# Scores of a differential attention taken over 32 partitions of each map, the two maps issued in turn, and the masked copies of the queries dropped

## The chip, the core and the metric

The kernel runs on one core of a Trainium2 chip. The metric is the device time of one execution in microseconds (us). TensorE (PE, with its weight loads as PEld) does the matrix products, VectorE (DVE) and ScalarE (ACT) work on what it leaves in PSUM, GpSimd (POOL) and SyncE (SP) mostly start transfers. PSUM is used here as four slots of 128 partitions by 1024 fp32 numbers, two banks each. TensorE has two clock levels, 1.2 and 2.4 GHz; the profile calls the granted one PEclk, as 0.50 and 1.00.

## What is computed

Two layers of a hybrid backbone over 256 context and 512 latent tokens, width 1024, all in fp32. Each layer runs three groups of heads side by side (a state space model, a differential attention, a latent attention) and then a mixture of 16 experts. Only the differential attention is touched. It has 4 heads; a head has two maps, each with its own queries and keys of 32 features, and one set of values of 64 features:

```
s1 = q1 . k1 * 32**-0.5        s2 = q2 . k2 * 32**-0.5      (per head, all keys)
map = softmax(s1) - lam * softmax(s2)
o   = rmsnorm(map @ v) * subln_w * (1 - lambda_init)
```

Latent queries read all 768 tokens, context queries the 256 of the context. In layer 0 both kinds of queries are computed, in layer 1 only the latent ones.

## The kernel before

Each engine has its own program, and the programs are held together by semaphores; the order on each engine is written out by hand. Weights come through a ring of four buffers of 2 MB that SyncE refills when TensorE has let one go.

**Queries and keys.** `QK` holds four blocks of 128 partitions by 768 tokens: block 0 has the queries of heads 0 and 1, block 1 those of heads 2 and 3, blocks 2 and 3 the keys in the same arrangement. Within a block, partitions 0 to 31 are map 0 of the even head, 32 to 63 its map 1, 64 to 95 and 96 to 127 the two maps of the odd head. ACT copies the four blocks out of PSUM (L862), DVE rotates their latent part (L1261 to L1266).

**Split copies.** A score product of one map must see 32 of these partitions alone. For that, `split_queries` (L863) makes for every head and map a copy of the whole query block in `QS`, multiplied by a column of ones and zeros (`K_MAP`), so that all partitions of other maps are zero. The copies of heads 0 and 1 are made ahead of the stage; those of head 2 and of head 3 are made in the middle of it, after the exponentials of the first unit of head 1 and of head 2 (`after_exps`, L869). `QS` holds four copies in turn, and TensorE waits for `q_split` before the first score of a head and map (L1884).

**The stage.** A unit is one head and one tile of 128 queries: 24 units in layer 0 (6 tiles a head, 2 of them context), 16 in layer 1. TensorE runs, for unit u, `scores(u+1)`, then the transposes of unit u (L1740), then `values(u-1)` (L1766). Scores of a map are one product per span of keys: for a latent tile 512 and then 256 keys, for a context tile 256 (`spans`, L121); map 0 is done before map 1. Every fp32 product is two records of the trace, each with its weight load. DVE takes the row maximum of each map (L1181), ACT the exponential with its row sum (L833), DVE forms the difference of the maps (`diff_weigh`: L1272, L1274, L1278), TensorE transposes it, ACT copies the transposes to SBUF (L739), TensorE multiplies them with the values, and DVE scales the result (L1282).

**Slots.** By `att_job` (L159) every kind of product has one PSUM slot of its own in the steady part: map 0, map 1, transposes, values. So the scores of map m of unit u+1 wait until ACT has taken the exponential of map m of unit u out of the same slot (`J.empty`, L1751), each map for itself.

The same function `attention` (L1743) serves the latent attention later in the layer, with one map (`maps` is 1). After the differential stage TensorE goes on with the products of the latent attention's inputs (`token_major`, L1732) and then waits for a block of modulation weights that SyncE can fetch only when those products are over.

Of the kernel before, what the change touches and what calls it, by code (L numbers as in the profile page):

```python
# [17 lines left out]
ACT = mybir.ActivationFunctionType  # L18
# [4 lines left out]
P = 128  # L23
# [4 lines left out]
TOK = CTX + SEQ  # L28
# [7 lines left out]
DH, DQ, DV = 4, 32, 64  # L36
# [22 lines left out]
K_MAP = K_EPS + 1  # L59
# [61 lines left out]
def spans(t):  # L121

    return ((0, CTX),) if t < CT else ((0, 512), (512, TOK))
# [7 lines left out]
def n_keys(t):  # L131
    return (CT if t < CT else NT) * P
# [26 lines left out]
def att_job(base, maps, n, u, kind, m=0):  # L159


    def start(i):
        return base + maps + i * (maps + 1) + max(0, i - 1)
    if kind == "score":
        return base + m if u == 0 else start(u - 1) + m
    if kind == "turn":
        return start(u) + (maps if u + 1 < n else 0)
    return base + n * (maps + 2) - 1 if u == n - 1 else att_job(base, maps, n, u + 1, "turn") + 1
# [128 lines left out]
def build(nc, T, out):  # L297
    JOB = JOBS
    with ExitStack() as ctx:
# [3 lines left out]
        def sem(name):  # L303
# [4 lines left out]
        K = sb("const", K_END)  # L308
# [28 lines left out]
        J = Slots(ps, [sem(f"ps_full{i}") for i in range(NSLOT)], [sem(f"ps_free{i}") for i in range(NSLOT)],  # L337
                  (s_load, 16 * N_FIRST))
        dve_step, act_step = sem("dve_step"), sem("act_step")
        dve_ph, act_ph, pool_ph = sem("dve_phase"), sem("act_phase"), sem("pool_phase")  # L340
        S = {n: sem(n) for n in [
            "silu_ready", "mod_rows", "xn_ready", "h_ready", "lam_dots", "lam_exps", "qk_roped", "q_split",
            "negmax", "prob_ready", "o_ss", "o_rstd", "lat_ss", "lat_rstd", "lat_scaled", "kr_ready", "kr_all",
            "q_roped", "conv_mid", "xbc_ready", "dt_exp", "dt_w", "dt_ln", "neg_a", "la_ready",
            "dt_neg", "turned_cums", "spread_cums", "decayed",
# [21 lines left out]
        def ar(at, n):  # L367
            assert at + n <= arena_cols, (at, n)
            return A[:, at:at + n]

        def view(ap, **kw):
            (k, n), = kw.items()
            return ap.rearrange(f"p ({k} n) -> p {k} n", **{k: n})
# [13 lines left out]
        QK = view(ar(a1, 4 * TOK), m=4)  # L387
        V = view(ar(a1 + 4 * TOK, NT * 256), t=NT)
        a2 = a1 + 4 * TOK + NT * 256
        rope_t = [ar(a2 + i * SEQ, SEQ) for i in range(2)]  # L390
        PD = [[ar(a2 + (2 * i + m) * TOK, TOK) for m in range(2)] for i in range(2)]
        PT_d = [ar(a2 + (4 + i) * TOK, TOK) for i in range(2)]
        QS = view(ar(a2 + 6 * TOK, 4 * TOK), m=4)
        osq = ar(a1, NT * 256)

        QT, KT = view(ar(a1, MH * TOK), h=MH), view(ar(a1 + MH * TOK, MH * TOK), h=MH)
# [318 lines left out]
        def _(act):  # L715
            a = Tally()
# [100 lines left out]
                        ins = modulate(hT[:, k, c0:c1], hT[:, k, c0:c1], k, s)  # L817
                ins.then_inc(S["h_ready"], 1)

            def softmax(l, heads, base, maps, P_of, PT_of, after_exps=None):  # L820

                units = [(h, t) for h in range(heads) for t in query_tiles(l)]
                n = len(units)
                for i in range(n + 1):
                    if i < n:
                        nk = n_keys(units[i][1])
                        if i >= 2:
                            act.wait_ge(*J.filled(att_job(base, maps, n, i - 2, "turn")))
                        for m in range(maps):
                            j = att_job(base, maps, n, i, "score", m)  # L830
                            act.wait_ge(*a.next(S["negmax"]))
                            c = 2 * (i % 2) + m
                            act.activation(P_of[i % 2][m][:, 0:nk], J.tile(j)[:, 0:nk], ACT.Exp,  # L833
                                           bias=nmax[:, c:c + 1], accum_out=esum[:, c:c + 1]).then_inc(*J.free(j))
                        if after_exps:
                            after_exps(i)
                    if i >= 1:
                        u = i - 1
                        nk = n_keys(units[u][1])
                        if u >= 2:  # L840
                            act.wait_ge(*J.filled(att_job(base, maps, n, u - 2, "value")))
                        j = att_job(base, maps, n, u, "turn")
                        copy_out(PT_of[u % 2][:, 0:nk], J.tile(j)[:, 0:nk], j)

            for l in range(DEPTH):
                def jb(n):
                    return JOB[l, n]
                rw, pc, q = row_l[l], par_l[l], query_tiles(l)
                nq = len(q)
# [9 lines left out]
                tq = q[0] * P  # L859
                for m in range(4):  # L860
                    c = tq if m < 2 else 0
                    copy_out(QK[:, m, c:TOK], J.tile(jb("qk") + m)[:, c:TOK], jb("qk") + m, scale=DQ ** -0.5 if m < 2 else 1.0)  # L862
                def split_queries(h):  # L863
                    for m in range(2):
                        i = 2 * (h % 2) + m
                        act.activation(QS[:, i, tq:TOK], QK[:, h // 2, tq:TOK], ACT.Copy,
                                       scale=K[:, K_MAP + i:K_MAP + i + 1]).then_inc(S["q_split"], 1)

                def after_exps(i):  # L869

                    h = i // nq
                    if i % nq == 0 and 1 <= h < DH - 1:
                        split_queries(h + 1)

                act.wait_ge(*a.next(S["qk_roped"]))
                split_queries(0)
                split_queries(1)
                for i, (t0, n) in enumerate(((0, 4), (4, 2))):
                    copy_out(V[:, t0:t0 + n, :].rearrange("p t n -> p (t n)"), J.tile(jb("v") + i)[:, 0:256 * n], jb("v") + i)
                act.wait_ge(*a.next(S["qk_roped"], 3))  # L880
                softmax(l, DH, jb("datt"), 2, PD, PT_d, after_exps)
                act.wait_ge(*a.next(S["o_ss"]))
                rsqrt(rstd[:, 4 * q[0]:4 * NT], ssum[:, 4 * q[0]:4 * NT], DV, S["o_rstd"])
                phase()
# [2 lines left out]
                for i in range(3):  # L887
                    j = jb("mla") + i
# [5 lines left out]
                for i in range(3):  # L894
                    j = jb("mlaT") + i
                    act.wait_ge(*J.filled(j))
                    v4 = J.tile(j)[:, :].rearrange("p (b q n) -> p b q n", b=2, q=4)
                    for s, (dst, r0, r1, col) in enumerate(((cq0, 0, P, R_QN), (cq1, 0, MQL - P, R_QN + 1),
                                                            (ckv, 0, P, R_KVN), (KT[:, 0, :], MN, MQK, None))):
                        ins = act.activation(dst[r0:r1, i * 256:i * 256 + 256].rearrange("p (b n) -> p b n", b=2),  # L900
                                             v4[r0:r1, :, s, :], ACT.Copy,
                                             scale=1.0 if col is None else pc[r0:r1, col:col + 1])
# [23 lines left out]
                for m in range(CONV_T + 1):  # L926
                    if m < CONV_T:
                        j = jb("xbc") + m
                        act.wait_ge(*J.filled(j))
                        act.activation(XB[:, m, :], J.tile(j)[:, 0:TOK], ACT.Identity, bias=pc[:, R_CB + m:R_CB + m + 1],  # L930
                                       scale=pc[:, R_CW + CONV_T + m:R_CW + CONV_T + m + 1]).then_inc(S["conv_mid"], 1)
# [8 lines left out]
                for g in range(SG):  # L940
                    r = slice(g * SN, (g + 1) * SN)
                    ins = act.activation(ET[r, 0:48].rearrange("p (a n) -> p a n", n=HPG),
                                         TOT[r, :].rearrange("p (a g n) -> p a g n", g=SG, n=HPG)[:, :, g, :], ACT.Exp)
# [757 lines left out]
        def _(pe):  # L1701
# [41 lines left out]
            def attention(l, heads, base, maps, score, P_of, PT_of, v_of):  # L1743
                units = [(h, t) for h in range(heads) for t in query_tiles(l)]
                n = len(units)

                def scores(u):
                    h, t = units[u]
                    for m in range(maps):
                        j = att_job(base, maps, n, u, "score", m)  # L1750
                        pe.wait_ge(*J.empty(j))  # L1751
                        o = J.tile(j)
                        for c0, c1 in spans(t):
                            lhs, rhs = score(h, m, t, c0, c1)
                            ins = mm(o[:, c0:c1], lhs, rhs, start=True, stop=True)  # L1755
                        ins.then_inc(*J.fill(j))

                def values(u):
                    h, t = units[u]
                    pe.wait_ge(*J.freed(att_job(base, maps, n, u, "turn")))  # L1760
                    j = att_job(base, maps, n, u, "value")
                    pe.wait_ge(*J.empty(j))
                    o = J.tile(j)
                    nk = n_keys(t) // P
                    for k in range(nk):
                        ins = mm(o[:, 0:64], PT_of[u % 2][:, k * P:(k + 1) * P], v_of(h, k), start=k == 0, stop=k == nk - 1)  # L1766
                    ins.then_inc(*J.fill(j))

                scores(0)
                for u in range(n):  # L1770
                    if u + 1 < n:
                        scores(u + 1)
                    pe.wait_ge(*w_.next(S["prob_ready"]))
                    turn_tile(att_job(base, maps, n, u, "turn"), lambda k: P_of[u % 2][0][:, k * P:(k + 1) * P],
                              n_keys(units[u][1]) // P)
                    if u:
                        values(u - 1)
                values(n - 1)
# [75 lines left out]
            for l in range(DEPTH):  # L1854
                def jb(n):
                    return JOB[l, n]
# [23 lines left out]
                pe.wait_ge(*J.freed(jb("v") + 1))  # L1880

                def diff_score(h, m, t, c0, c1):
                    if t == q[0] and c0 == 0:
                        pe.wait_ge(*w_.next(S["q_split"]))  # L1884
                    return QS[:, 2 * (h % 2) + m, t * P:(t + 1) * P], QK[:, 2 + h // 2, c0:c1]

                attention(l, DH, jb("datt"), 2, diff_score, PD, PT_d, lambda h, k: V[:, k, h * DV:(h + 1) * DV])

# [455 lines left out]
```

## Time and profile before

| what | value |
|---|---|
| median of 3 runs | 2383.15 us (2360.4 to 2384.03) |
| time of the profiled execution | 2385.03 us |
| its span, first to last instruction | 2383.2 us |
| mean granted clock of TensorE | 0.919 |
| differential stage of layer 0, first score to the next stage's product | 119.9 to 225.4 us |
| differential stage of layer 1 | 1360.1 to 1440.8 us |
| TensorE busy | 2078.7 us (87%) |

The profile is one execution. Its page gives busy times, a strip of 40 slices of the span, the chain of work that ended last, and groups of instructions by line. Beside the page, the trace was asked for the chain of waits and for the instructions of some stretches in order of time, and for busy times with the granted clock in stretches. A line is that of the helper in the kernel that issues the instruction, so a line such as L1740 serves several stages.

### The profile page before, as it was taken

The numbers are of one execution on the slowest core, as the hardware profiler recorded it, in microseconds if no ns is written. First come the engines' busy times: TensorE is split into PE (matmuls) and PEld (weight loads), VectorE is DVE, ScalarE is ACT, GpSimd is POOL, SyncE is SP. The second block draws the span as 40 slices with busy tenths as digits, with TensorE's granted clock in tenths as the row PEclk, the third lists the DMA queues.
The fourth block names the chain that finished last, engine by engine and source line by source line (L and its number), as shares of the span: only waits on it lengthen the run. The fifth ranks groups of instructions, "written<-read, shape, count | busy, mean of one in ns | idle before, by whom it ended". The sixth has DMA issues, their size and how long they took to land.

```text
span 2383.2 us, 25446 instructions
## 1 busy us (share of the span) xinstructions
PE 2078.7 (87%) x10774; PEld 1033.7 (43%) x10774; DVE 602.1 (25%) x1099; ACT 519.9 (22%) x1001; POOL 205.8 (9%) x219
## 2 busy tenths in 40 slices
PE   4989999998959999999997999999976777777876
PEld 2666456644433333333334676466533222222322
DVE  2165142244231111111104272332444100000002
ACT  4153243253310000000005161341422000000002
POOL 1200000021000111111111000000200100000000
PEclk9999889998979999999997998799978888889897
DMA  9410403102057999999997202231114899999997
GB/s 336 136 36 1 177 1 124 71 1 89 36 205 279 396 395 394 403 395 395 396 379 253 71 1 98 79 110 57 41 67 158 315 402 405 402 402 402 401 402 264
DMA packets 165953, 534.52 MB, mean 224 GB/s; under 512 B 10184, under 2 KB 18738, under 8 KB 165842
## 3 DMA queue, kind: packets, MB, share of 16 engines
q1 hardware_dynamic: 147792, 487.39, 52.6%
q0 software_dynamic: 16384, 40.21, 6.0%
q10 hardware_dynamic: 1666, 5.31, 0.6%
q8 instruction: 86, 1.41, 0.2%
q14 instruction: 25, 0.20, 0.0%
HBM read 507.72 MB, written 25.17 MB: 224 GB/s over the span
## 4 chain that ended last, share of the span: by engine, by line
PE 71%; DMA 16%; DVE 6%; ACT 4%; issue 2%; SPq 0%; ACTq 0%; POOL 0%; DVEq 0%; POOLq 0%
PE ps L2224 16%; PE ps L1723 9%; DMA ring<-in_w_up 8%; DMA arena<-in_w_up 6%; PE ps L2152 6%; PE ps L2278 5%; PE ps L2233 5%; PE ps L1755 4%; PE ps L1732 4%; PE ps L1766 3%; PE ps L1740 3%; PE ps L2287 2%; PE ps L2047 2%; DMA ring<-in_ada_w 1%; PE ps L1788 1%
## 5 line engine op out<-in xcount | busy, mean ns | idle before, releaser
L2224 PE MATMUL ps<-ring,arena 128*64 128x512 f32 x1184 | 286.8, 638 | 54.4 <-DMA ring<-in_w_up 42.5
L2224 PE MATMUL ps<-arena 128*64 128x512 f32 x864 | 212.1, 644 | 45.9 <-DMA arena<-in_w_up 33.1
L1723 PE MATMUL ps<-arena,ring 128*128 128x256 f32 (+1 forms) x640 | 204.5, 482 | 8.9 <-ACT arena L787 5.9
L2224 PEld LDWEIGHTS ps<-ring,arena 128*64 128x64 f32 x1184 | 93.3, 146 | 233.3 <-issue 233.3
L1723 PEld LDWEIGHTS ps<-arena,ring 128*128 128x128 f32 x640 | 123.2, 193 | 88.9 <-issue 70.4
L1755 PE MATMUL ps<-arena 128*128 128x256 f32 (+3 forms) x432 | 151.6, 485 | 7.9 <-ACT arena L833 4.4
L2224 PEld LDWEIGHTS ps<-arena 128*64 128x64 f32 x864 | 68.6, 148 | 178.5 <-issue 178.5
L739 ACT ACTIVATE arena<-ps 128x768 f32<-128x768 f32 (+7 forms) x134 | 99.5, 746 | 205.1 <-PE ps L1723 74.2
L2152 PE MATMUL ps<-ring,arena 128*128 128x512 f32 x320 | 139.6, 594 | 0.9 <-DVE arena L1530 0.9
L1644 DVE TENSOR_TENSOR arena<-arena,ps 128x512 f32<-128x512 f32 x32 | 22.0, 688 | 463.4 <-ACT arena L1083 463.4
L2278 PE MATMUL ps<-ring,arena 128*64 128x512 f32 x608 | 136.6, 594 | 2.1 <-ACT arena L1097 1.4
L630 POOL DMA_INDIRECT expert_sums<-arena,small x32 | 52.4, 1639 | 866.4 <-ACT arena L1090 806.8
L833 ACT ACTIVATE arena<-ps,nmax 128x768 f32<-128x768 f32 (+1 forms) x120 | 97.2, 813 | 131.9 <-DVE nmax L1181 120.9
L1083 ACT ACTIVATE arena<-ps 128x512 f32<-128x512 f32 x32 | 19.1, 597 | 450.6 <-PE ps L2224 450.6
L1181 DVE TENSOR_REDUCE nmax<-ps 128x1 f32<-128x768 f32 (+1 forms) x120 | 98.5, 846 | 69.2 <-PE ps L1755 69.2
L1732 PE MATMUL ps<-ring,arena 128*128 128x256 f32 (+1 forms) x384 | 106.3, 440 | 0.0
L1766 PE MATMUL ps<-arena 128*128 128x64 f32 x832 | 106.1, 278 | 0.0
L1740 PE MATMUL ps<-const,arena 128*128 128x128 f32 x624 | 88.3, 281 | 19.7 <-DVE arena L1278 10.7
L1766 PEld LDWEIGHTS ps<-arena 128*128 128x128 f32 x832 | 103.8, 200 | 0.0
L1755 PEld LDWEIGHTS ps<-arena 128*128 128x128 f32 (+1 forms) x432 | 75.8, 190 | 59.6 <-issue 51.0
L2278 PE MATMUL ps<-arena 128*64 128x512 f32 x416 | 93.6, 594 | 0.0
L2152 PEld LDWEIGHTS ps<-ring,arena 128*128 128x128 f32 x320 | 60.0, 190 | 73.9 <-issue 72.5
(298 smaller groups left out, 2192.0 us busy)
## 6 DMA issues: line engine op xcount, KB each, us to landing
ring<-in_w_up SPq DMA_DIRECT2D x38, 2048.0 KB, 17.3
ring<-in_w_down SPq DMA_DIRECT2D x38, 2048.0 KB, 24.1
ring<-in_w_gate SPq DMA_DIRECT2D x36, 2048.0 KB, 23.2
arena<-in_w_gate SPq DMA_DIRECT2D x28, 2048.0 KB, 22.8
arena<-in_w_up SPq DMA_DIRECT2D x26, 2048.0 KB, 17.0
arena<-in_w_down SPq DMA_DIRECT2D x26, 2048.0 KB, 24.6
ring<-in_ada_w SPq DMA_DIRECT2D x24, 2048.0 KB, 13.9
ring<-in_w_in SPq DMA_DIRECT2D x6, 2048.0 KB, 8.1
```

Of the source, the lines that this page charges most:

```text
L739: act.activation(dst, src, func, scale=scale).then_inc(*J.free(j))
L833: act.activation(P_of[i % 2][m][:, 0:nk], J.tile(j)[:, 0:nk], ACT.Exp, bias=nmax[:, c:c + 1], accum_out=esum[:, c:c + 1]).then_inc(*J.free(j))
L1181: dve.tensor_reduce(nmax[:, c:c + 1], J.tile(j)[:, 0:nk], AX_X, ALU.max, negate=True).then_inc(S["negmax"], 1)
L1723: ins = mm(o[0:n, c0:c1], w[:, k, col:col + n], hT[:, k, c0:c1], start=k == 0, stop=k == KD - 1)
L1732: ins = mm(o[:, i * stride:i * stride + n], hT[:, k, t * P:(t + 1) * P], w[:, k, :], start=k == 0, stop=k == KD - 1)
L1740: ins = pe.transpose(o[:, k * P:(k + 1) * P], src(k), ident)
L1755: ins = mm(o[:, c0:c1], lhs, rhs, start=True, stop=True)
L1766: ins = mm(o[:, 0:64], PT_of[u % 2][:, k * P:(k + 1) * P], v_of(h, k), start=k == 0, stop=k == nk - 1)
L2152: ins = mm(o[:, hf * 512:(hf + 1) * 512], mixT[i % 2][:, k, :], wo[hf][:, k, :], start=k == 0, stop=k == KD - 1)
L2224: ins = mm(ps[0][hf * 64:hf * 64 + 64, col:col + 512], xl[e % 2][:, at:at + CAP_L], w[:, c, hf * 512:hf * 512 + 512], start=b + c == 0, st ...
L2233: ins = mm(ps[1][32 * i:32 * i + 32, 0:512], xc[e % 2][:, at:at + CAP_C], w[:, c, hf * 512:hf * 512 + 512], start=b + c == 0, stop=b * c == 3)
L2278: ins = mm(ps[1][hf * 64:hf * 64 + 64, 512:1024], hT_l[e % 2][:, at:at + CAP_L], w[:, c, hf * 512:hf * 512 + 512], start=b + c == 0, stop= ...
```

## The change

The split copies are no longer made, nor waited for. A score product takes the 32 partitions of its map from `QK` directly, for the queries (its weights) and the keys (its moving operand), so it uses 32 rows of TensorE's array in place of 128. Both slots are waited for before the first product, and the two maps are issued in turn, span by span. The latent attention takes the same path with one map, where nothing changes.

```diff
-        QS = view(ar(a2 + 6 * TOK, 4 * TOK), m=4)
...
-            def softmax(l, heads, base, maps, P_of, PT_of, after_exps=None):
+            def softmax(l, heads, base, maps, P_of, PT_of):
...
-                        if after_exps:
-                            after_exps(i)
...
-                def split_queries(h):
-                    for m in range(2):
-                        i = 2 * (h % 2) + m
-                        act.activation(QS[:, i, tq:TOK], QK[:, h // 2, tq:TOK], ACT.Copy,
-                                       scale=K[:, K_MAP + i:K_MAP + i + 1]).then_inc(S["q_split"], 1)
-
-                def after_exps(i):
-
-                    h = i // nq
-                    if i % nq == 0 and 1 <= h < DH - 1:
-                        split_queries(h + 1)
-
-                act.wait_ge(*a.next(S["qk_roped"]))
-                split_queries(0)
-                split_queries(1)
...
-                act.wait_ge(*a.next(S["qk_roped"], 3))
-                softmax(l, DH, jb("datt"), 2, PD, PT_d, after_exps)
+                softmax(l, DH, jb("datt"), 2, PD, PT_d)
...
                 def scores(u):
                     h, t = units[u]
-                    for m in range(maps):
-                        j = att_job(base, maps, n, u, "score", m)
+                    jobs = [att_job(base, maps, n, u, "score", m) for m in range(maps)]
+                    for j in jobs:
                         pe.wait_ge(*J.empty(j))
-                        o = J.tile(j)
-                        for c0, c1 in spans(t):
+                    for c0, c1 in spans(t):
+                        for m, j in enumerate(jobs):
                             lhs, rhs = score(h, m, t, c0, c1)
-                            ins = mm(o[:, c0:c1], lhs, rhs, start=True, stop=True)
-                        ins.then_inc(*J.fill(j))
+                            ins = mm(J.tile(j)[:, c0:c1], lhs, rhs, start=True, stop=True)
+                            if c1 == n_keys(t):
+                                ins.then_inc(*J.fill(j))
...
                 def diff_score(h, m, t, c0, c1):
-                    if t == q[0] and c0 == 0:
-                        pe.wait_ge(*w_.next(S["q_split"]))
-                    return QS[:, 2 * (h % 2) + m, t * P:(t + 1) * P], QK[:, 2 + h // 2, c0:c1]
+                    r = slice(DQ * (2 * (h % 2) + m), DQ * (2 * (h % 2) + m + 1))
+                    return QK[r, h // 2, t * P:(t + 1) * P], QK[r, 2 + h // 2, c0:c1]
```

## Rows read from the trace of the kernel before

**Rows 1.** The page: the chain that ended last, share of the span by engine.

```profile
PE 71%; DMA 16%; DVE 6%; ACT 4%; issue 2%; SPq 0%; ACTq 0%; POOL 0%; DVEq 0%; POOLq 0%
```

**Rows 2.** Chain of waits, layer 1's stage: start us, us, what (xcount of records).

```profile
1373.04 2.64 PE ps L1755 x8
1375.68 0.66 PE ps L1740 x6
1376.33 1.29 PE ps L1766 x12
...
1427.97 2.63 PE ps L1755 x8
```

**Rows 3.** Chain of waits, layer 0's stage and behind it.

```profile
145.25 1.65 ACT arena L866 x2
...
170.40 1.65 ACT arena L866 x2
...
225.36 32.12 PE ps L1732 x96
257.49 7.86 DMA ring<-in_ada_w
```

**Rows 4.** Instructions in order of time, one step of layer 0: start us, us, instruction.

```profile
130.41 1.82 DVE L1181 TENSOR_REDUCE nmax<-ps 128x1 f32<-128x768 f32 x2
...
131.46 0.90 ACT L833 ACTIVATE arena<-ps,nmax 128x768 f32<-128x768 f32 x1 [2.25 <-DVE nmax L1181]
...
132.35 0.89 ACT L833 ACTIVATE arena<-ps,nmax 128x768 f32<-128x768 f32 x1
...
132.50 2.85 PE L1755 MATMUL ps<-arena 128*128 128x512 f32 x8 [0.50 <-ACT arena L833]
...
133.42 0.17 DVE L1272 RECIPROCAL rcol<-esum 128x2 f32<-128x2 f32 x1 [1.00 <-ACT arena L833]
...
134.81 1.82 DVE L1181 TENSOR_REDUCE nmax<-ps 128x1 f32<-128x768 f32 x2
```

**Rows 5.** TensorE in order of time, state space stage: whole array, four 32-row groups, two 64-row groups.

```profile
486.24 3.70 PE L2047 MATMUL ps<-ring,arena 128*128 128x512 f32 x8
489.87 1.14 PE L2034 MATMUL ps<-resid 32*128 32x512 f32 x8
...
514.63 0.70 PE L2073 MATMUL ps<-arena,resid 64*128 64x256 f32 x4 [0.47 <-DVE arena L1471]
```

**Rows 6.** Stretches: A:B us and length, busy us (records) by engine, PEclk, DMA share, GB/s.

```profile
119.90:216.30 96.40, 85.62 (x459) 61.92 (x460) 66.80 (x138) 52.56 (x119) 0.00 (x0) 1.00 0.06 23
...
226.60:230.00 3.40, 3.40 (x7) 1.91 (x6) 2.73 (x3) 0.63 (x3) 0.00 (x0) 0.50 0.00 0
230.00:257.40 27.40, 27.40 (x90) 16.54 (x89) 2.00 (x7) 1.69 (x4) 0.00 (x0) 1.00 0.00 1
...
299.70:308.40 8.70, 8.70 (x12) 1.58 (x12) 6.50 (x8) 0.81 (x1) 3.31 (x4) 0.50 0.00 0
...
567.90:571.30 3.40, 1.43 (x11) 0.85 (x10) 3.33 (x6) 3.17 (x9) 0.00 (x0) 1.00 1.02 419
...
571.30:578.10 6.80, 4.08 (x5) 1.80 (x6) 5.68 (x8) 5.01 (x18) 0.00 (x0) 0.50 0.11 43
```

**Rows 7.** TensorE in order of time: 64-row matmuls of the state space stages.

```profile
568.78 1.14 PE L2073 MATMUL ps<-arena,resid 64*128 64x256 f32 x8 [0.58 <-DVE arena L1469]
...
1746.33 2.08 PE L2073 MATMUL ps<-arena,resid 64*128 64x256 f32 x8 [2.50 <-DVE arena L1469]
```

**Rows 8.** Chain of waits, pieces that ran at PEclk 0.50.

```profile
299.71 8.66 PE ps L1929 x10
...
1434.54 1.22 PE ps L1740 x6
1435.76 5.01 PE ps L1766 x24
...
1496.65 1.10 PE ps L1917 x2
```

More of the change, by code:

```diff
@@ L341, in build @@
         S = {n: sem(n) for n in [
-            "silu_ready", "mod_rows", "xn_ready", "h_ready", "lam_dots", "lam_exps", "qk_roped", "q_split",
+            "silu_ready", "mod_rows", "xn_ready", "h_ready", "lam_dots", "lam_exps", "qk_roped",
             "negmax", "prob_ready", "o_ss", "o_rstd", "lat_ss", "lat_rstd", "lat_scaled", "kr_ready", "kr_all",
```

## Prediction

> **What bounds the kernel now.** The page first: TensorE is busy 87% of the span and carries 71% of the chain that ended last [rows 1], so a step off its chain is worth nothing by itself. The change touches two stretches of 105.5 and 80.7 us; of them I read the chain of waits, then the instructions in order of time.
>
> In layer 1 the chain is TensorE alone: scores 2.64, transposes 0.66, values 1.29 [rows 2]. Thirteen of these steps lie between the first and the last such row, (1427.97 - 1373.04) / 12 = 4.58 us each. The split copies do not show: they are hidden.
>
> In layer 0 a step can close a loop that leaves TensorE out [rows 4]: maximum of map 0 at 130.41, exponentials at 131.46 and 132.35, the difference of the maps from 133.42, maximum again at 134.81. So DVE and ACT alone need 4.40 us for a latent unit, only 0.18 under TensorE's 4.58. There the copies do show: 1.65 us of ACT in the middle of the chain, twice, 25.15 us apart [rows 3]. That distance is one head's period: four latent and two context steps.
>
> **The change, part by part.**
>
> *Copies.* Eight in each layer go. The four ahead of the stage lie beside TensorE's products: 0. In layer 0 the two pairs on the chain are worth 0 to 1.65 each, as the ACT copy and the transposes behind them may then wait for DVE; I take 0.8 each, -1.6. In layer 1 they lie beside a full TensorE chain: 0 (if TensorE became short there, ACT's copies would already be gone).
>
> *Semaphores.* The waits on `q_split` cost nothing now, as the copies are made a head ahead. No transfer is added, removed or moved past another, and POOL and SP have no instruction in the diff. Behind layer 0's stage the next product (32.12 us) and the wait for modulation weights (7.86 us) move with its end [rows 3], because that transfer starts when the product is over: a gain or a loss here goes to the end of the kernel.
>
> *Score products side by side.* No row before has two 32-row groups, used twice in turn. Nearest are four groups of 32 rows: eight records of 512 columns in 1.14 us, where eight of the whole array take 3.70; and two groups of 64 rows, four records of 256 columns in 0.70 [rows 5]. So groups do run beside each other. Bounds for a latent unit's eight records: together, 1.14 + 2 x 0.22 for the 256-column records = 1.57 (a 512-column record takes 8.66 / 10 = 0.87 at half the clock [rows 8], so 0.43 at the full one, and 0.22 with half the columns); one after another, 2.85 as now [rows 4]. I take 1.57, as every record of another group in rows 5 overlaps.
>
> *The wait for both slots.* Now map 0 starts when the first exponential is out (132.50, beside the second one). After, it starts after the second: 132.35 + 0.89 + 0.15 = 133.39. Queued behind this wait on TensorE are the transposes, but these need the difference of the maps, which ends later still. With 1.57 both maps are ready at 134.96 and DVE's maximum starts at 135.00 in place of 134.81. The loop becomes 4.40 + 0.19 = 4.59 us: the same as TensorE's 4.58. **So at 2.4 GHz the shorter products buy nothing**: DVE and ACT need the time that TensorE gives back. Sum at this clock: -1.6 for the copies, and +0.19 on the few steps of layer 0 that ran in 4.40 (at most one in three of 16, +1.0).
>
> *The clock.* This is what decides. Through the 96.4 us of layer 0's stage TensorE is granted 1.00 [rows 6]. It falls elsewhere, though TensorE is not left alone: in the stretch at 567.9 us it did 1.43 us of work, 1.14 of it 64-row matmuls [rows 6, 7], and right behind it was granted 0.50 for 6.80 us. At 1746.33 the same kind of matmul runs for 2.08 us in place of 1.14 [rows 7], at the low clock, and does not lift it. Nor do 32x32 matmuls: for 8.70 us TensorE was busy without a break on ten of them, all at 0.50 [rows 6, 8]. What lifts it is the whole array without a pause: at 226.6 us 3.4 us of L1732's, then 1.00 for the next 27.4 us [rows 6]. So in these rows work on a part of the array does not hold the clock as whole-array work does. The change turns the longest piece of each step, 2.64 of 4.58 us of whole-array matmuls, into 1.57 on a quarter or a half of it, and leaves about 4.59 - 1.57 - 0.66 - 1.29 = 1.07 us idle. At the start of each stage, and in layer 0's context units, there is little but such scores between the waits. I expect the clock to fall there, and nothing later in the stage to lift it, since no step is whole-array work without a pause.
>
> The Trainium skill ("TensorE: Matmul & The Clock Gate", "Why this matters for your kernels") says that the clock is kept by leaving no long idle gap between bursts. By that rule it would stay up here, where the gap is about one microsecond, and the sum would be rival B's. I go by rows 6 and 7, where the clock fell and stayed down among short matmuls on part of the array.
>
> *A step at 1.2 GHz.* Transposes 1.22; values 5.01 for 24 records, so 2.50 for 12; a 512-column record 8.66 / 10 = 0.87, a 256-column one 0.43 to 0.55 [rows 8]. Scores: 2 x 0.87 + 2 x 0.43 + 0.3 for filling and draining (1.14 - 2 x 0.43) = 2.9. Sum 6.6 us; from 6.3 (no drain) to 7.0 (0.55 and a drain on each side). The DVE and ACT loop would be 133.39 + 2.9 + 0.04 - 130.41 = 5.9: below it, so TensorE bounds.
> Layer 1: 16 x (6.6 - 4.58) = +32, less 3 because its last transposes and values, 1.22 and 5.01, ran at 0.50 already: **+29** (+24 to +36).
> Layer 0: a head's work on TensorE is 4 x 2.9 + 2 x 1.2 for scores, 28 x 0.20 for transposes, 56 x 0.21 for values: 31. Of its 25.15 us before, about 22 were TensorE work (4 x 2.64 + 2 x 1.1 for scores, 28 x 0.11 and 56 x 0.108 by rows 2); the other 3 are waits at context units, which mostly stay. So 34.5 (31 to 37.5), +9.3 a head, x 4 = +37, less 3 for its tail, which was as slow: **+34** (+20 to +46). The copies are in this.
> Sum +63; with the two changes per step between 32 and 128 rows, which rows 5 show small but not free, I take +65 (+44 to +82).
>
> **Base.** The sum is made against the profiled execution, 2385.03 us, of which 2383.2 is span; it lies 1.9 above the median, 2383.15. 2385 + 65 = **2450**.
>
> **Rivals.**
> A, my forecast: the clock falls at the start of both stages and stays down: 2450 (2429 to 2467). Chance 0.65.
> B, the clock stays: one mechanism, TensorE's grant through both stages. For it: context units of layer 0 already have pauses and kept 1.00. Against it: rows 6 and 7. It decides at the first steps of each stage. Price -1.6 + 1.0 and little else: 2384 (2378 to 2390), not slower. Chance 0.15.
> C, the clock comes and goes, or only one stage loses it: 32-row matmuls count for more than I read, so the denser latent steps lift it. Between a few slow steps and one whole stage, +10 to +40: 2395 to 2425. Chance 0.16.
> D, the two maps do not run side by side, so the change does not do what it says. For it: a group is used a second time behind the other, which no row shows. Then map 0 is full after about 2.4 us: 133.39 + 2.4 + 0.04 = 135.83 against 134.81, +1.0 a step, 32 latent steps, +32 - 1.6: 2415 at the high clock. Chance 0.04.
>
> **Numbers.** Within 1% (2361 to 2409; about what a measurement of this kernel can tell from no change, as its three runs lie 1% apart): B's 0.15 less 0.01, and a third of C: 0.19. Faster by more than 1%: even without any wait for the copies B gives some 5 us; 0.02. Slower: the rest, 0.79. The range leaves out most of B and the outer ends of A: 2392 to 2470. A's own is 2429 to 2467.
>
> **What would show it.** Clock: PEclk of both stages near 0.50, and transposes of a latent unit 1.2 us in place of 0.66; if near 1.00, A falls. Overlap: L1755's eight records in about 1.6 us at 1.00 or 2.9 at 0.50; more than 4 at 0.50 speaks for D. Wait: scores start behind the second exponential of the unit before. Step: 6.3 to 7.0 us, the chain again TensorE alone; steps of 4.6 with TensorE idle about 1 us in each would be B. Copies: no L866 on ACT. Behind the stage: L1732's 32 us and the transfer's 8 us as before. I would be wrong above all if the transposes and values of the steps, which stay whole-array work, keep the clock where it is.

## The result, and the profile after

The changed kernel takes 2455.49 us (median of five runs, 2440.32 to 2460.21); the kernel before takes 2383.15. The ratio is 1.029, with a 95% interval from 1.025 to 1.033: slower. Ratios, here and below, are of executions within 1.5% of the quickest of their kernel. The execution profiled for the page is the quickest of the five, 2440.32 us with a span of 2438.5; the other four lie between 2452.77 and 2460.21. A second trace of the same kernel (the last experiment) is of a 2457.78 us execution, and both are used below.

First the page of the kernel after: its chain by engine, the clock in 40 slices, and the score records (out<-in, rows, tile, count, then busy us and mean ns of one).

```profile
PEclk9955799998978999999998956699979798898897
PE 72%; DMA 15%; DVE 7%; ACT 4%; issue 2%; SPq 0%; ACTq 0%; POOL 0%; DVEq 0%; POOLq 0%
L1736 PE MATMUL ps<-arena 32*128 32x256 f32 (+3 forms) x432 | 153.6, 721 | 15.6 <-ACT arena L832 12.0
```

By the shares TensorE seems as it was [rows 1]. But the clock's third and fourth slices (122 to 244 us) stand at 5, and so does the twenty-fourth (1402 to 1463 us), inside layer 1's stage. The score records now have 32 rows.

Then windows of the kernel after, cut where the clock changes: A:B and length, busy us (records) of PE, PEld, DVE, ACT and POOL, PEclk, DMA share, GB/s. They answer to [rows 6] and, for layer 1, to the window of the kernel before that follows them.

```profile
117.60:121.50 3.90, 1.57 (x10) 0.96 (x10) 2.18 (x7) 1.21 (x5) 0.00 (x0) 1.00 0.89 300
121.60:264.50 142.90, 126.80 (x486) 93.25 (x487) 67.89 (x137) 50.64 (x116) 0.00 (x0) 0.50 0.02 7
...
1384.40:1391.20 6.80, 3.47 (x22) 2.27 (x22) 3.90 (x6) 1.87 (x4) 0.00 (x0) 1.00 0.90 308
1391.40:1496.00 104.60, 101.52 (x396) 76.34 (x395) 51.70 (x89) 39.41 (x76) 0.00 (x0) 0.50 0.00 1
```

```profile
1360.00:1431.50 71.50, 69.48 (x379) 51.15 (x379) 52.52 (x90) 41.11 (x79) 0.00 (x0) 1.00 0.09 30
```

In both stages the clock is 1.00 (2.4 GHz) for the first few microseconds and 0.50 (1.2 GHz) to the end. In layer 1 TensorE is busy 101.52 of 104.60 us and yet isn't lifted. Where the kernel before ran 96.4 us of layer 0 at 1.00 with pauses of 11 us in all [rows 6], and 71.5 us of layer 1 with pauses of 2, the kernel after runs everything but the first 4 and 7 us at half speed.

The chain of waits of the kernel after, in layer 1's stage (start us, us, engine and line):

```profile
1395.49 1.47 PE ps L1721 x6
1396.96 2.45 PE ps L1748 x12
1399.42 2.86 PE ps L1736 x8
...
1480.86 2.86 PE ps L1736 x8
...
1491.18 5.01 PE ps L1748 x24
1496.19 31.97 PE ps L1713 x96
```

It is TensorE alone, as in [rows 2], but a step takes (1480.86 - 1399.42) / 12 = 6.79 us in place of 4.58: 2.86 for scores, 1.47 for transposes, 2.45 for values. In layer 0 the score rows at 170.21, 206.39 and 242.56 put a head's period at 36.2 us, where it was 25.15 [rows 3].

The balance, in us, from the first score record of a stage to the first record of L1713 (L1732 before):

| stretch | before | after | second trace of after |
|---|---|---|---|
| layer 0's stage | 105.25 | 146.89 | 146.90 |
| from its end to the first score of the latent attention | 94.03 | 80.11 | 93.46 |
| layer 1's stage | 80.51 | 111.54 | 111.53 |
| end of the execution against before (span) | | +55.3 | +72.8 |

The two stages lost 41.6 and 31.0 us in both traces. The start of layer 0's stage is 2.3 earlier; that much comes and goes by itself, as two kernels of the experiments that are alike up to there start it at 118.3 and 123.3. What makes the profiled execution the quickest lies elsewhere, in 14 us that came back behind layer 0, in products that the change doesn't touch. Windows of before, then of after, of the latent attention's first query and rotation products:

```profile
275.30:319.20 43.90, 42.97 (x71) 12.71 (x71) 11.34 (x15) 7.96 (x10) 3.31 (x4) 0.58 0.26 96
```

```profile
314.00:344.60 30.60, 29.13 (x70) 9.70 (x70) 11.34 (x15) 7.95 (x10) 3.31 (x4) 0.89 0.38 140
```

Some seventy records, the same in both, cost 43.9 us at a clock of 0.58 and 30.6 at 0.89. In the second trace the low clock is there again, and the 13 us with it. So the change costs 70 to 73 us, and one execution in five shows 15 less.

### The profile page after: what moved, and what is told of

Read it like the earlier page. It is cut to its first block, busy times and chain, and to the rows that moved or that the text cites. A ratio compares the mean times of both kernels' runs of the same rounds, so it can differ in the third digit from the quotient of the medians.

```text
span 2438.5 us, 25452 instructions
## 1 busy us (share of the span) xinstructions
PE 2127.5 (87%) x10774; PEld 1077.5 (44%) x10774; DVE 604.5 (25%) x1099; ACT 507.9 (21%) x985; POOL 205.9 (8%) x219
## 4 chain that ended last, share of the span: by engine, by line
PE 72%; DMA 15%; DVE 7%; ACT 4%; issue 2%; SPq 0%; ACTq 0%; POOL 0%; DVEq 0%; POOLq 0%
PE ps L2205 15%; PE ps L1704 8%; DMA ring<-in_w_up 8%; DMA arena<-in_w_up 6%; PE ps L2133 6%; PE ps L1736 5%; PE ps L2259 5%; PE ps L1748 5%; PE ps L2214 5%; PE ps L1713 4%; PE ps L1721 4%; PE ps L2268 2%; PE ps L2028 2%; DMA ring<-in_ada_w 1%; ACT arena L832 1%
## 5 line engine op out<-in xcount | busy, mean ns | idle before, releaser
L1736 PE MATMUL ps<-arena 32*128 32x256 f32 (+3 forms) x432 | 153.6, 721 | 15.6 <-ACT arena L832 12.0
L1748 PE MATMUL ps<-arena 128*128 128x64 f32 x832 | 143.3, 341 | 0.0
L1748 PEld LDWEIGHTS ps<-arena 128*128 128x128 f32 x832 | 143.1, 263 | 0.0
L1721 PE MATMUL ps<-const,arena 128*128 128x128 f32 x624 | 112.0, 330 | 20.0 <-DVE arena L1259 12.9
L1721 PEld LDWEIGHTS ps<-const,arena 128*128 128x128 f32 x624 | 87.3, 169 | 59.4 <-issue 24.3
L1713 PE MATMUL ps<-ring,arena 128*128 128x256 f32 (+1 forms) x384 | 105.7, 438 | 0.0
L1736 PEld LDWEIGHTS ps<-arena 32*128 32x128 f32 (+1 forms) x432 | 66.8, 270 | 68.8 <-issue 54.1
## 6 DMA issues: line engine op xcount, KB each, us to landing
ring<-in_ada_w SPq DMA_DIRECT2D x24, 2048.0 KB, 13.6
```

What stands on the lines that cost most here:

```text
L1713: ins = mm(o[:, i * stride:i * stride + n], hT[:, k, t * P:(t + 1) * P], w[:, k, :], start=k == 0, stop=k == KD - 1)
L1721: ins = pe.transpose(o[:, k * P:(k + 1) * P], src(k), ident)
L1736: ins = mm(J.tile(j)[:, c0:c1], lhs, rhs, start=True, stop=True)
```

## The experiments

Three theories were to be told apart. **Narrow products**: scores on 32 of 128 rows do not hold the clock, however busy TensorE is (forecast A of the prediction). **Pauses**: the score products became short, TensorE stands idle between them, and this drops the clock. **Order**: waiting for both slots and issuing the maps in turn is what costs.

### The order alone, on whole rows

The kernel before, masked copies and 128 rows kept, with the scores of the changed kernel:

```
 def scores(u):
-    for m in range(maps):
-        j = att_job(base, maps, n, u, "score", m)
+    jobs = [att_job(base, maps, n, u, "score", m) for m in range(maps)]
+    for j in jobs:
         pe.wait_ge(*J.empty(j))
+    for c0, c1 in spans(t):
+        for m, j in enumerate(jobs):
...
```

> The order alone: the masked copies stay and the score products use all 128 rows as before, but both slots are waited for and the maps are issued in turn. Theory Clock (the loss of the change comes from the clock, which falls because the score products use 32 rows): both stages stay at PEclk 1.00. There is no overlap, so map 0 is full only after about 2.4 us; a latent step is about 5.4 us in place of 4.58, layer 1's stage about 80.7 + 16 x 0.8 = 94 us, layer 0's about 105.5 + 13 = 119, the whole about 2410. Rival Wait (the loss comes from the wait for both slots and the order): the stages are as long as in the changed kernel, 147 and 112 us, and the whole is about 2450, at whatever clock.

Measured: 2418.13 us (four runs, 2399.49 to 2422.88), ratio 1.013 (1.006 to 1.020). Stages 128.3 and 92.3 us. Windows of this kernel, layer 0 and layer 1, then its chain in layer 1:

```profile
123.30:251.60 128.30, 100.61 (x496) 72.26 (x497) 69.77 (x143) 54.97 (x124) 0.00 (x0) 0.92 0.05 17
...
1387.50:1476.00 88.50, 74.06 (x397) 54.35 (x397) 55.47 (x94) 43.12 (x84) 0.00 (x0) 1.00 0.07 24
```

```profile
1413.02 2.82 PE ps L1755 x8
1415.83 0.67 PE ps L1740 x6
1416.50 0.82 ACT arena L833
1417.38 0.99 ACT arena L833 x2
1418.51 2.82 PE ps L1755 x8
```

The order has a price of its own when the products are long: 1418.51 - 1413.02 = 5.49 us a step against 4.58, since two whole maps must follow the second exponential. But TensorE now pauses 14 us in layer 1 and holds 1.00 until 4 us before the end: there neither the order nor these pauses drop the clock. In layer 0 they may: idle times reach 2.1 us there (1.5 before), and ahead of the stage's last products the clock falls five times, at 128.1 us first, where the kernel before held 1.00. But each time it is back within 4 us, and the mean is 0.92.

### The 32 rows alone, in the old order

The reverse: the changed kernel with the scores function of before, one map after the other and a wait for each slot.

> The 32 rows alone: no copies, products on the 32 rows of a map, but map 0 whole before map 1 and each waiting for its own slot, as before. Theory Clock: both stages fall to PEclk 0.50 near their start. If the second map's products pass those of the first that still wait for their rows, scores take about 2.9 us at 1.2 GHz and the stages are as in the changed kernel, 147 and 112 us (whole about 2455); if they start only behind the first map's last one, scores take about 4.8 and a step about 8.5: layer 1's stage near 138 us, the whole near 2510. Rival Wait: with the old waits the stages are as before, 105 and 81 us, the whole about 2383.

Measured: 2453.22 us (four runs, 2448.33 to 2457.39), ratio 1.031 (1.025 to 1.036). Windows of this kernel, and its chain in layer 1:

```profile
123.00:260.20 137.20, 129.59 (x485) 94.82 (x483) 68.00 (x136) 50.09 (x113) 0.00 (x0) 0.50 0.01 5
...
1399.40:1504.00 104.60, 102.62 (x397) 76.92 (x394) 51.73 (x90) 39.41 (x76) 0.00 (x0) 0.50 0.00 1
```

```profile
1407.49 2.87 PE ps L1736 x8
1410.35 1.47 PE ps L1721 x6
1411.83 2.45 PE ps L1747 x12
1414.28 2.87 PE ps L1736 x8
```

The 32 rows alone cost nearly all of it: 111.5 us in layer 1, as in the changed kernel, and 141.9 in layer 0. The order is worth nothing in layer 1 and 5 us in layer 0. One thing more: the eight records take 2.87 us although the second map's four are issued behind all of the first's. They run beside each other without being issued in turn.

### Whole rows, half the columns

To separate rows from length: 128 rows and the masked copies, the new order, but only the first half of each span's columns.

```
 for c0, c1 in spans(t):
+    e = c0 + (c1 - c0) // maps
     for m, j in enumerate(jobs):
+        lhs, rhs = score(h, m, t, c0, e)
+        ins = mm(J.tile(j)[:, c0:e], lhs, rhs, start=True, stop=True)
...
```

> Pauses without narrow products: the masked copies and all 128 rows, the changed order and both waits, but only the first half of each span's key columns is multiplied (the other half is left out, and what the slot held is read in its place). TensorE then has about the work time and the pauses of the changed kernel, on the whole array. Theory Clock: PEclk stays at 1.00, a latent step is 4.6 us with TensorE idle about 1 us in each, the stages are near 103 and 80 us and the whole near 2383. Rival Pauses (the clock falls because TensorE pauses about 1 us per step, whatever the rows): PEclk falls to 0.50 in both stages, steps near 6.6 us, the whole near 2450.

Measured: 2386.8 us (ten runs), ratio 1.001 (0.999 to 1.004). Stages 111.4 and 79.1. Windows of this kernel, and a piece of its chain:

```profile
118.30:229.70 111.40, 82.66 (x496) 75.02 (x497) 69.19 (x143) 54.92 (x124) 0.00 (x0) 0.86 0.06 20
...
1379.00:1440.00 61.00, 48.87 (x352) 44.14 (x350) 46.38 (x82) 36.21 (x71) 0.00 (x0) 1.00 0.00 1
```

```profile
1415.40 1.55 PE ps L1756 x8
1416.94 0.80 PE ps L1740 x6
...
1419.78 1.55 PE ps L1756 x8
```

This separates the theories. A unit's eight records take 1.55 us, as pairs of 32 rows do at full clock (next experiment), and in the 61 us shown TensorE stands idle for 12 and the clock is 1.00. It does fall in this kernel: seven times in layer 0, and in layer 1 at 1371.9 us, early in the stage. In the kernel after it fell at the same place, and much the same idle time of TensorE (in brackets) stands ahead of both falls, here and then in the kernel after:

```profile
1371.16 0.88 PE L1740 MATMUL ps<-const,arena 128*128 128x128 f32 x6 [3.13 <-DVE arena L1278]
```

```profile
1390.58 0.89 PE L1721 MATMUL ps<-const,arena 128*128 128x128 f32 x6 [3.28 <-DVE arena L1259]
```

But here the clock comes back each time, in layer 1 at 1378.8 us:

```profile
1371.90:1378.80 6.90, 5.79 (x25) 5.33 (x24) 4.16 (x7) 4.67 (x10) 0.00 (x0) 0.51 0.00 0
```

In the kernel after no step brings it back. So **pauses** falls as the cause of a clock that stays down: products just as short, with 12 us of gaps around them, leave it up when they use all the rows. That the pause brings the clock down at the start, on whole rows and on 32, is likely, but not shown. The step is 1419.78 - 1415.40 = 4.38 us, one with a copy in it longer. Half the score work bought 1.4 us in the whole of layer 1's stage (80.51 to 79.1), 6.9 us of which, near the start, ran low; layer 0's became 6 us longer (111.4 against 105.25), at a clock of 0.86.

### Whole-array filling in the steps

The changed kernel, with an unread product on all rows (384 columns) ahead of each unit's scores, and seven of them ahead of the fourth unit:

```
+    def filler(u, first):
+        if maps == 2 and u >= 3:
+            o = J.tile(att_job(base, maps, n, 1, "value"))
+            for _ in range(first if u == 3 else 1):
+                mm(o[:, 512:896], V[:, 0, 0:P], hT[:, 0, 0:384], start=True, stop=True)
 def scores(u):
     h, t = units[u]
+    filler(u, 7)
```

> More work on TensorE: the changed kernel, with one product of 128 rows by 384 columns that nobody reads ahead of the scores of every unit from the fourth on (0.64 us at 2.4 GHz, in the idle time that a step of 4.6 us would have), and seven of them ahead of the fourth unit, to lift the clock. Theory Clock: it falls at the start as in the changed kernel, is lifted by the burst of 9 us and stays at 1.00; layer 1's stage is about 81 + 5 + 9 = 95 us in place of 112, layer 0's about 103 + 16 = 120 in place of 147, the whole near 2412: faster with more work. Rival Wait or Pauses: the added products only add, 9 + 13 x 0.6 us a stage and more, and the whole is 2470 or above.

Measured: 2437.03 us, but from 2407.6 to 2453.01 in four runs; ratio 1.015 (1.007 to 1.024), unclear. The trace is of the slowest, 2453.01. Windows of layer 0, then of layer 1, and its chain there:

```profile
139.60:281.60 142.00, 138.97 (x480) 92.64 (x479) 59.96 (x121) 44.92 (x101) 0.00 (x0) 0.50 0.00 1
...
1426.40:1436.50 10.10, 9.07 (x32) 6.34 (x31) 5.87 (x11) 5.15 (x10) 0.00 (x0) 0.50 0.00 2
1436.60:1501.40 64.80, 59.38 (x373) 40.69 (x372) 45.28 (x78) 33.46 (x65) 0.00 (x0) 1.00 0.00 1
```

```profile
1444.76 1.54 PE ps L1743 x7
1446.32 0.97 DVE nmax L1162
1447.38 0.83 ACT arena L832
1448.27 0.99 ACT arena L832 x2
1449.26 0.14 issue
1449.39 1.54 PE ps L1743 x7
```

In layer 1 more work on TensorE made the stage 23 us shorter (88.6 against 111.5): the clock came back at 1436.6 and stayed until 7 us before the end. The pairs of 32 rows then take 1.54 us, and the step is 1449.39 - 1444.76 = 4.63, bound by VectorE, ScalarE and the wait. In layer 0 it missed: 120 us was expected and 163 came. The clock rose there at 129.3 and fell again at 139.5 for good, so in this execution the filler only added time. The other three were 7 to 45 us quicker; what layer 0 did in them, no trace shows.

### The first head on whole rows

Does it take the thin start of a stage to lose the clock? Head 0 keeps two masked copies, made ahead of the stage, and 128 rows; the other three have 32:

```
 def diff_score(h, m, t, c0, c1):
+    if h == 0:
...
+        return QS[:, m, t * P:(t + 1) * P], QK[:, 2, c0:c1]
```

> Where the clock falls: the changed kernel, but head 0 keeps masked copies (made ahead of the stage) and products of 128 rows; heads 1 to 3 use 32 rows. Theory Clock: PEclk holds through most of head 0 and falls for good within the first units of head 1, also in layer 1, where there are no context units: about 25 to 30 us behind the start of each stage. Layer 1's stage then takes about 8 + 4 x 5.4 + 12 x 6.8 = 111 us, layer 0's about 140. Rival Start (only the thin start of a stage brings the clock down, and the steady steps with 32 rows would have held it): PEclk stays at 1.00 through layer 1's stage, with steps of 4.6 us: about 85 us.

Measured: 2444.02 us (two runs), ratio 1.025 (1.021 to 1.029). Stages 140.8 and 108.3. Windows of this kernel in layer 1, and its chain over the fall:

```profile
1409.70:1423.30 13.60, 11.89 (x79) 8.98 (x78) 9.38 (x18) 7.36 (x15) 0.00 (x0) 1.00 0.01 2
1423.40:1502.90 79.50, 77.51 (x308) 59.35 (x306) 38.54 (x67) 29.12 (x56) 0.00 (x0) 0.50 0.00 1
```

```profile
1421.47 1.56 PE ps L1742 x8
1423.03 1.18 PE ps L1727 x6
1424.21 2.45 PE ps L1754 x12
1426.66 2.86 PE ps L1742 x8
```

On head 0's whole rows the clock falls once, from 1402.8 to 1409.7 us, and comes back. In head 1 it falls for good, in the middle of steady steps that had begun at 1.00: at 1421.47 the 32-row records still take 1.56 us, at 1426.66 they take 2.86. Layer 0 does the same (down from 129.7 to 133.1, for good from 153.6). A thin start is not needed.

### The first head on whole rows, the rest filled

The last edit with a filler from the fourth unit on, of 384 columns in a latent unit and twice 512 in a context unit:

```
+    for _ in range(2 if units[u][1] < CT else 1):
+        c = 512 if units[u][1] < CT else 384
+        mm(o[:, 512:512 + c], V[:, 0, 0:P], hT[:, 0, 0:c], start=True, stop=True)
```

> The change at the high clock: as the kernel with head 0 on 128 rows, and from the fourth unit on a product of 128 rows by 384 columns that nobody reads ahead of each unit's scores (two of 512 columns ahead of a context unit's). Theory Clock: PEclk stays at 1.00 in nearly all of both stages, latent steps of heads 1 to 3 take 4.6 us, bounded by DVE and ACT and the wait for both slots; layer 1's stage about 85 us, layer 0's about 112, the whole about 2395 (2380 to 2410). If the clock falls in spite of the filling, 2440 and above.

Measured: 2413.72 us (ten runs, 2390.44 to 2427.93), ratio 1.010 (1.007 to 1.013); not in the 2380 to 2410 expected. The trace is of a 2403.32 us execution. Windows of this kernel, both layers:

```profile
119.30:260.70 141.40, 128.95 (x551) 84.95 (x551) 70.45 (x143) 51.79 (x120) 0.00 (x0) 0.74 0.04 16
...
1382.70:1461.30 78.60, 70.26 (x426) 48.64 (x427) 55.49 (x94) 41.07 (x80) 0.00 (x0) 1.00 0.08 28
```

Layer 1 did as expected: 1.00 until 3 us before the end, stage 82.0 us, a step of 4.63 in which TensorE waits for VectorE and ScalarE. Compared with the experiment before, whole-array work that nobody reads makes it 26 us shorter. Layer 0 missed by 29: expected 112, measured 141, with the clock falling three times.

### The same in the old order

> The wait for both slots, priced at the high clock: as the filled kernel with head 0 on 128 rows, but map 0 whole before map 1, each waiting for its own slot. At 1.00 map 0 starts beside the second exponential again. If the wait for both costs what the prediction said (0.19 us a latent step), the 12 latent steps of heads 1 to 3 take 4.40 to 4.45 us here and 4.6 there, and head 0 takes 4.6 in place of 5.4: layer 1's stage about 6 us shorter than in the other, the whole about 2383 and 10 shorter. If the wait costs nothing, the steps of heads 1 to 3 are equal in both.

Measured: 2397.95 us (ten runs, 2365.11 to 2412.7). Ratio 1.001 (0.997 to 1.004); the trace is of a 2403.52 us execution. Stages 127.2 and 80.4. The chain of this kernel in layer 1, its first and last score rows:

```profile
1399.24 1.50 PE ps L1750 x8
...
1448.27 1.64 PE ps L1750 x8
```

Eleven steps of (1448.27 - 1399.24) / 11 = 4.46 us, against 4.63 with the wait for both slots. The wait costs 0.18 a step. The stage got only 1.6 us shorter where some 6 were expected: head 0 became 1.1 shorter and these eleven steps 1.9, but the rest 1.4 longer, as the clock fell 7 us before the end here and 3 us before it there.

### The kernel before without copies in the stage

The copies of heads 2 and 3 are left out, and these heads read the old ones. The edit drops the call of `after_exps` and the later waits on `q_split`.

> The price of the copies: the kernel before, without the four copies that each layer makes in the middle of the stage (heads 2 and 3 read those of heads 0 and 1 instead; part of the computation is left out). If the prediction's 0.8 us each pair in layer 0 holds, layer 0's stage is 1.6 us shorter than 105.25 (0 to 3.3), and layer 1's 80.5 is unchanged; the clock stays at 1.00, the whole 2382.

Measured: 2381.59 us (eight runs), ratio 1.000 (0.997 to 1.002). Layer 0's stage is 104.04 against 105.25. Of these 1.2 us, 0.6 lie where the copies were: from the first score to the last transposes it is 218.71 - 120.00 = 98.71 us against 219.25 - 119.91 = 99.34. The rest lies behind, where there are none: the clock fell at 219.9 and 219.8 us, here nearer to the end of the stage. Layer 1's is 77.8 against 80.51, and that isn't the copies either: in this execution the clock held to the end of the stage, and its last 24 value records took 2.63 us in place of 5.01 [rows 8].

### The changed kernel once more

> The changed kernel once more, unaltered, for a second trace: where its profiled execution gave 13.3 us back. In that one the products behind layer 0's stage, from the end of the stage to the first score of the latent attention, took 80.1 us in place of 94.0, and its 2440 us is the shortest of the five executions (the others 2453 to 2460). Theory Luck of the clock: the gain is no part of the change; an execution near 2455 has this stretch at 91 to 95 us, most of it at PEclk 0.50 as before, and the stages at 147 and 112 us. Rival Behind (the change itself shortens that stretch, as it comes later and its weights are there sooner): it takes about 80 us again, also in an execution near 2455, and the difference lies elsewhere.

Measured: 2459.0 us (2457.78 and 2460.22), ratio 1.031 (1.026 to 1.036), stages 146.90 and 111.53. One window of its latent attention's products:

```profile
312.00:346.00 34.00, 31.76 (x41) 7.85 (x42) 5.20 (x7) 5.17 (x9) 3.10 (x3) 0.52 0.41 151
```

The stages repeat to 0.01 us; the gain behind layer 0 does not. In the traces of the other experiments the stretch from layer 0's stage to the first latent score takes 91 to 97 us, but for one (the first head on whole rows, filled) with 82.

## Why the prediction was right, and where not

**The clock: right, and shown, but for why it falls at the start.** PEclk is 0.50 in both stages from 3.9 and 6.9 us after their starts, and no step lifts it. That it stays down comes with the 32-row scores, not with the pauses or the order: the second experiment (32 rows alone) and the third (whole rows, products as short) show it. That such scores can also bring it down is shown by the kernel with head 0 on whole rows, at 1423.3 us. The fall at the start the prediction put down to work on a part of the array, but on whole rows with half the columns the clock fell there too. Its row at 567.9 us can't tell the two apart either, as TensorE was idle for 2.0 of the 3.4 us before that fall [rows 6]. The Trainium skill ("TensorE: Matmul & The Clock Gate", "Why this matters for your kernels") has the rule that the clock is kept where no long idle gap is left between bursts. On 32 rows the measurement differs: in the kernel with head 0 whole, TensorE was idle for only 1.7 of the 13.6 us before the clock fell at 1423.3, the longest time 1.0. On whole rows it agrees: busy 48.87 of 61.00 us, in short pauses, the clock stayed high. The measurement decides.

**The overlap: right.** Eight records take 1.54 to 1.56 us at 1.00 (1.57 predicted) and 2.86 at 0.50 (2.9 predicted). Rival D falls. That products in different row groups run at once is also what the Trainium skill says ("TensorE: Matmul & The Clock Gate", "Why this matters for your kernels"), and the trace agrees: the same eight records took 2.64 us of the chain on whole rows [rows 2].

**"At 2.4 GHz the shorter products buy nothing": right.** No kernel shows the change itself at that clock. Where the clock was given back, the step is 4.63 us (4.59 predicted) with VectorE and ScalarE in the chain, 4.46 without the wait for both slots, and 4.38 on whole rows with half the columns; before it was 4.58 (over twelve steps, not thirteen as the prediction says; its division is right). The wait for both slots costs 0.18, predicted 0.19. So in layer 1 rival B's sum was sound, only its clock was not to be had; layer 0 never ran at 1.00 throughout with short products.

**The step at 1.2 GHz: one term too small.** Predicted 6.6, measured 6.79. The scores (2.9 to 2.86) and the values (2.50 to 2.45) fit. The six transposes take 1.47 on the chain in place of 1.22. The prediction took its 1.22 from a piece of [rows 8] as one at half the clock. A window of the kernel before on that very piece shows that it wasn't wholly so:

```profile
1434.50:1435.80 1.30, 1.26 (x8) 1.27 (x9) 0.00 (x0) 0.00 (x0) 0.00 (x0) 0.66 0.00 0
1435.80:1441.00 5.20, 5.20 (x25) 5.20 (x25) 0.47 (x2) 0.81 (x1) 0.00 (x0) 0.50 0.01 3
```

The clock fell inside it; the mean there is 0.66, so 1.22 is no price of the low clock. The 2 us set aside for changes between 32 and 128 rows don't show: 2.86 + 1.47 + 2.45 is 6.78 of the 6.79. In layer 1 the stage lost 31.0 in place of 29. In layer 0 a head has 28 transposes, 28 x (1.47 - 1.22) / 6 = 1.2 us, which is most of what its period lacked: 36.2 measured, 34.5 predicted, and the stage lost 41.6 in place of 34 (inside the 20 to 46 given). Around the context units the chain still goes over maximum and exponentials (two steps of 6.0 us from 158.25 to 170.21), as was assumed.

**The copies: smaller than taken.** 0.6 us in layer 0 against 1.6 predicted (0 to 3.3 by the bounds given), and nothing on the chain of layer 1.

**"A loss goes to the end": half right.** What follows layer 0's stage moved along: 31.59 us for L1713 (32.12 before), a longest wait of the transfers for these products of 179.1 us (138.0 before), and 17.8 us from the first modulation product to the latent attention's first query product (17.9 before). The transfer's own 7.86 us no longer stand in the chain there, though: VectorE and ScalarE stand in their place, for the same time. And the step missed that the products after these run at a clock that differs between executions of one kernel. This took 14 us back in the profiled execution and not in the second trace. The prediction laid its sum against one execution and had no term for that. The forecast of 2450 against a median of 2455.5 therefore holds two misses: a sum of 65 where the traces show 70 to 73 before the clock's give and take, and nothing for that give and take.

**What stays open.** Why the filled kernels lose the clock in layer 0, wholly or in part, though they hold it in layer 1. Layer 0 alone has context units, in which TensorE waits longer; that they are to blame is argued, not shown, and waits alone don't keep the clock down there: in the filled kernel with head 0 whole TensorE was busy all the time from 195.1 to 225.7 us, at 0.50. Nor do the runs tell how many rows it takes, or whether it is the rows or that two products run at once: only 32 rows in pairs and 128 rows one by one were tried in this stage.

## What to carry to other kernels

Before packing small products into row groups, read what bounds the step: here the packing halved the longest product, but at full clock VectorE and ScalarE needed the whole step anyway, so there was next to nothing to win. And read what holds the clock: here scores on a quarter of the rows cost the other products of the stage half their speed, which neither their own duration nor TensorE's busy share shows. When a term is taken from a row at the low clock, look at the granted clock of just that row.

## What was not expected

- Products of another row group run beside a map issued wholly ahead of them (2.87 us for eight records, 2.86 when issued in turn).
- The clock falls for good in the middle of a row of equal steps (at 1423.3 us, 28.7 us into the stage of the kernel with head 0 whole), and not only where the work is thin. On whole rows it falls too, but comes back.
- Unread work on TensorE, which in layer 1 gave the clock back as expected (stage 23 and 26 us shorter), did not do so in layer 0: the traced executions show a stage 16 us longer in one kernel and the same in another, and 14 us shorter than in that one only in the old order.
- The same products behind layer 0 took 43.9 or 30.6 us in two executions, at clocks of 0.58 and 0.89; the stretch that holds them was long, 91 to 97 us, in nine of the eleven traces.
